# Sample states of a Mamba-2 scan: masking B and stacking both groups, or masking the weighed x and going group by group

**Profile.** How to read it: one execution, slowest core, us unless ns; L and a number is a source line. 1 busy time by engine, 2 the same in 40 slices (tenths; PEclk the granted TensorE clock), 3 DMA queues, 4 the chain that set the end, 5 groups by cost and what they waited for, 6 DMA issues and landing times.

```text
span 3389.2 us, 49710 instructions
## 1 busy us (share of the span) xinstructions
PE 3175.1 (94%) x19290; PEld 2596.5 (77%) x19290; DVE 1871.5 (55%) x3006; ACT 1210.4 (36%) x2294; POOL 656.1 (19%) x663
## 2 busy tenths in 40 slices
PE   7899999888899999999999998998798999999997
PEld 4455467557799999999854554775498999999996
DVE  5579784425754433434464996734366543434346
ACT  4256714352521221212243666244434221212223
POOL 0000000020043433324200000001202433324331
PEclk9899999898999999999999999998899999999998
DMA  4111105344011111111121111241710111111111
GB/s 141 48 31 35 39 24 159 96 139 116 13 35 53 35 53 50 35 53 35 63 52 42 37 36 31 87 140 46 223 31 25 35 54 50 35 53 35 56 36 69
DMA packets 168246, 205.74 MB, mean 61 GB/s; under 512 B 61185, under 2 KB 136258, under 8 KB 166850
## 3 DMA queue, kind: packets, MB, share of 16 engines
q1 hardware_dynamic: 155330, 194.08, 19.2%
q10 hardware_dynamic: 12672, 8.39, 0.9%
HBM read 189.33 MB, written 13.08 MB: 60 GB/s over the span
## 4 chain that ended last, share of the span: by engine, by line
PE 75%; DVE 8%; issue 8%; ACT 4%; SPq 2%; DMA 2%; POOL 0%; DVEq 0%; ACTq 0%; POOLq 0%; PEldq 0%
PE PS L800 46%; PE PS L781 9%; PE PS L813 2%; PE PS L882 2%; SPq L455 2%; PE PS L914 2%; DVE MIX L1789 1%; ACT X L1416 1%; PE PS L1010 1%; PE PS L840 1%; PE PS L975 1%; DMA RING<-cache_k 1%; PE PS L1165 1%; PE PS L1076 1%; ACT WORK_parts L1414 1%
## 5 line engine op out<-in xcount | busy, mean ns | idle before, releaser
L800 PE MATMUL PS<-WORK_parts,WHIGH_parts 128*128 128x352 f32 x3936 | 807.3, 326 | 18.9 <-DVE MIX_parts L2330 10.5
L800 PEld LDWEIGHTS PS<-WORK_parts,WHIGH_parts 128*128 128x128 f32 x3936 | 669.6, 190 | 22.8 <-issue 22.8
L800 PE MATMUL PS<-WORK_parts,RING_parts 128*128 128x352 f32 x3024 | 655.9, 325 | 0.0
L781 PE MATMUL PS<-X,RING 128*128 128x512 f32 (+1 forms) x1824 | 591.1, 487 | 7.0 <-DVE WORK L1807 5.2
L781 PEld LDWEIGHTS PS<-X,RING 128*128 128x128 f32 x1824 | 299.5, 191 | 298.5 <-issue 296.3
L800 PEld LDWEIGHTS PS<-WORK_parts,RING_parts 128*128 128x128 f32 x3024 | 520.5, 189 | 0.0
L1789 DVE SCALAR_TENSOR_TENSOR WORK<-WORK,VEC 128x1072 f32<-128x1072 f32 (+1 forms) x236 | 466.6, 1977 | 8.4
L1365 ACT ACTIVATE WORK<-PS 128x32 f32<-128x32 f32 (+8 forms) x444 | 192.4, 491 | 762.8 <-PE PS L800 566.8
L519 POOL TENSOR_TENSOR RING_parts<-RING,WHIGH_parts 128x1024 fp32r<-128x1024 f32 (+2 forms) x184 | 373.1, 2027 | 429.6 <-ACT WHIGH_parts L1365 425.5
L800 PE MATMUL PS<-X_parts,WHIGH_parts 128*128 128x352 f32 x2016 | 436.8, 325 | 0.0
L1787 DVE TENSOR_SCALAR WORK<-WORK,VEC 128x1072 f32<-128x1072 f32 (+1 forms) x90 | 70.3, 781 | 517.1 <-ACT WORK L1365 517.1
(11 more groups left out here) (343 smaller groups left out, 3833.7 us busy)
## 6 DMA issues: line engine op xcount, KB each, us to landing
RING<-w_up SPq DMA_DIRECT2D x88, 512.0 KB, 3.5
RING<-cache_k SPq DMA_DIRECT2D x256, 128.0 KB, 2.2
RING<-cache_v SPq DMA_DIRECT2D x200, 128.0 KB, 2.7
RING<-w_in SPq DMA_DIRECT2D x46, 512.0 KB, 3.5
RING<-w_down SPq DMA_DIRECT2D x80, 256.0 KB, 2.6
RING<-cache_v ACTq DMA_DIRECT2D x56, 128.0 KB, 3.3
RING<-cache_kidx SPq DMA_DIRECT2D x192, 32.0 KB, 1.7
WORK<-w_out SPq DMA_DIRECT2D x12, 512.0 KB, 6.2
```

The source lines that it names most:

```text
L781: mm = pe.matmul(job_psum(n, w, first=first), stationary(k), moving(k)[:, first:first + w], start=k == 0, stop=k == k_tiles - 1)
L800: mm = pe.matmul(thirds(n)[:, third, :], a, x[:, third * THIRD:(third + 1) * THIRD], start=k == 0 and part == 0, stop=k == tiles - 1 and p ...
```

**Starting point.**

| what | value |
|---|---|
| time, median of three | 3393.57 us (3391.02 to 3394.84) |
| profiled execution, own time | 3391.02 us |
| its span in the profile | 3389.2 us |
| PE busy | 3175.1 us (94%) |
| DVE busy | 1871.5 us (55%) |
| ACT busy | 1210.4 us (36%) |
| mean granted TensorE clock | 0.971 |
| granted clock, 636 to 638 us | 1.00 |
| granted clock, 640 to 643.5 us | 0.50 |
| granted clock, 655 to 658 us | 0.50 |
| granted clock, 661 to 665 us | 1.00 |

**Computes.**

```python
# x: 8 heads of 64; bm, cm: 2 groups of 64 states, 4 heads each; h: state of each sample and head
cum = jnp.cumsum(dac, axis=1)
cb = jnp.einsum('bthn,bshn->btsh', cc, bc) * decay
y = jnp.einsum('btsh,bshp->bthp', cb, xc)
y = y + jnp.einsum('bthn,bhpn->bthp', cc, h) * jnp.exp(cum)[..., None]
last = cum[:, -1]
w_s = jnp.exp(last[:, None, :] - cum)
h = h * jnp.exp(last)[:, :, None, None] + jnp.einsum('bshn,bshp->bhpn', bc * w_s[..., None], xc)
```

**Modification.** CE of the ninth chunk is computed as for the others, by one operation without zeros. The products with the sample states go group by group: 64 matmul calls of 64 rows and 4 columns for 32 calls of 128 rows and 8 columns, with a semaphore between the groups. B is not masked; XW is, for one sample at a time into one of two buffers (XWB, in the place of DEC), and PE follows sample by sample. The masking comes behind the YT operations and the gating of MIX. The decay of HS comes behind the last of PE's matmuls instead of beside them.

```diff
-        B_BY_SAMPLE = DEC
+        XWB = DEC.rearrange("p a b -> p (a b)").rearrange("p (a b) -> p a b", a=2)
...
+                            else:
+                                for b in range(DEC_BATCH):
+                                    mm = pe.matmul(y(h)[:, b * DEC_SEQ:(b + 1) * DEC_SEQ], HS[gr, b, j, :],
+                                                   CE[gr, j, b * DEC_SEQ:(b + 1) * DEC_SEQ], start=False,
+                                                   stop=b == DEC_BATCH - 1, skip_group_check=True)
                         return mm
-                    def from_sample_states():
-
-                        for b in range(DEC_BATCH):
-                            t = slice(b * DEC_SEQ, (b + 1) * DEC_SEQ)
-                            for j in range(4):
-                                both = bank(5, 512, slice(j % 2 * 64, j % 2 * 64 + 64)).rearrange("p (g x) -> p g x", g=2)
-                                mm = pe.matmul(both[:, :, j // 2 * P:j // 2 * P + NS][:, :, t], HS[:, b, j, :],
-                                               CE[:, j, 0:2 * NS].rearrange("p (g t) -> p g t", g=2)[:, :, t],
-                                               start=False, stop=b == DEC_BATCH - 1, skip_group_check=True)
-                        return mm
+                    if last:
+                        pe.wait_ge(ssm_loaded, 16)
+                    from_state(0).then_inc(ssd["first_group"], 1)
                     if not last:
-                        from_state(0).then_inc(ssd["first_group"], 1)
...
+                    pe.wait_ge(ssd["first_group"], 2 * ch + 2)
+                    from_state(1).then_inc(ssd["y"], 1)
+                    if last:
                         for b in range(DEC_BATCH):
-                            if b == DEC_BATCH - 2:
-                                pe.wait_ge(ssd["masked"], 2)
+                            pe.wait_ge(ssd["masked"], b + 1)
                             for g in range(2):
                                 gr = slice(g * 64, g * 64 + 64)
                                 mm = pe.matmul(bank(2 + b // 2, 512, gr)[:, (b % 2) * 256:(b % 2) * 256 + 256],
-                                               B_BY_SAMPLE[rows, b, gr], XW[rows, 4 * g:4 * g + 4, :], start=True, stop=True)
-                        mm.then_inc(ssd["h"], 1)
+                                               BTOK[rows, gr], XWB[rows, b % 2, g * 256:(g + 1) * 256],
+                                               start=True, stop=True)
+                            mm.then_inc(ssd["h"], 1)
...
-                        for g in range(2):
-                            gr = slice(g * 64, g * 64 + 64)
-                            dve.memset(CE[gr, :, (1 - g) * L:(2 - g) * L], 0.0)
-                            ins = dve.tensor_tensor(CE[gr, :, g * L:(g + 1) * L], XBC[gr, 5, cols].unsqueeze(1).broadcast_to([64, 4, L]),
-                                                    E2[gr, :, 0:L], ALU.mult)
-                        ins.then_inc(ssd["weighed"], 1)
+                    dve.tensor_tensor(CE[:, :, 0:L], XBC[:, 5, cols].unsqueeze(1).broadcast_to([P, 4, L]),
+                                      E2[:, :, 0:L], ALU.mult).then_inc(ssd["weighed"], 1)
...
-                    else:
-                        dve.tensor_tensor(B_BY_SAMPLE[rows, :, :], BTOK[rows, :].unsqueeze(1).broadcast_to([L, DEC_BATCH, P]),
-                                          c("bsel", NS).unsqueeze(2).broadcast_to([L, DEC_BATCH, P]), ALU.mult
-                                          ).then_inc(ssd["masked"], 1)
...
-                    if last:
-                        for j in range(4):
-                            e = E2[:, j, 0:NS].rearrange("p (b t) -> p b t", t=DEC_SEQ)[:, :, DEC_SEQ - 1:DEC_SEQ]
-                            ins = dve.tensor_tensor(HS[:, :, j, :], HS[:, :, j, :],
-                                                    e.broadcast_to([P, DEC_BATCH, HEAD]), ALU.mult)
-                            if j == 0:
-                                ins.then_inc(ssd["masked"], 1)
                     y = MIX[:, 0:4, cols]
                     gated = step.mark(dve.tensor_tensor(y, y, YT[:, :, 0:L], ALU.mult))
...
-                        step.wait(gated)
-                        dve.wait_ge(ssd["h"], 1)
+                        for b in range(DEC_BATCH):
+                            if b >= 2:
+                                dve.wait_ge(ssd["h"], b - 1)
+                            dve.tensor_scalar(XWB[rows, b % 2, :], XW[rows, :, :].rearrange("p h d -> p (h d)"),
+                                              c("bsel", NS)[:, b:b + 1], None, ALU.mult).then_inc(ssd["masked"], 1)
+                        dve.wait_ge(ssd["h"], DEC_BATCH)
+                        for j in range(4):
+                            e = E2[:, j, 0:NS].rearrange("p (b t) -> p b t", t=DEC_SEQ)[:, :, DEC_SEQ - 1:DEC_SEQ]
+                            ins = dve.tensor_tensor(HS[:, :, j, :], HS[:, :, j, :],
+                                                    e.broadcast_to([P, DEC_BATCH, HEAD]), ALU.mult)
+                        step.then_wait(ins)
                         dve.tensor_tensor(HS[:, :, :, :].rearrange("p b j d -> p (b j d)"),
                                           HS[:, :, :, :].rearrange("p b j d -> p (b j d)"), bank(2, 2048), ALU.add
                                           ).then_inc(ssd["state"], 1)
```

More of the change, by code:

```diff
@@ L1129, in close_chunk @@
                             pe.matmul(bank(1, 256, gr), BTOK[:, gr], XW[:, 4 * g:4 * g + 4, :], start=True, stop=True)
-                        pe.wait_ge(ssd["first_group"], 2 * ch + 2)
-                        from_state(1).then_inc(ssd["y"], 1)
-                    else:
-                        pe.wait_ge(ssm_loaded, 16)
-                        from_sample_states().then_inc(ssd["y"], 1)
-                        pe.wait_ge(ssd["masked"], 1)
+                    pe.wait_ge(ssd["first_group"], 2 * ch + 2)
+                    from_state(1).then_inc(ssd["y"], 1)
+                    if last:
                         for b in range(DEC_BATCH):
-                            if b == DEC_BATCH - 2:
-                                pe.wait_ge(ssd["masked"], 2)
+                            pe.wait_ge(ssd["masked"], b + 1)
                             for g in range(2):
```

**Outcome.** The kernel now needs 0.67% more time.

The changed kernel took 3418.38 us, the median of four runs (3408.66 to 3422.05), and the kernel before 3394.2 us: +24.2 us between the medians, a ratio of 1.0067 with a 95% interval of 1.005 to 1.0084. Three more of its runs took 3415.64 to 3420.1 us. Slower, as forecast, but outside the stated 3400 to 3414 us. Timed again on another chip, five rounds of both in turn, the ratio was 1.0041 (1.0026 to 1.0056), with medians of 3427.15 and 3410.66 us. A ratio is an estimate over all the runs and not the quotient of the medians.

The account below looks back on a forecast made before the run. PE and DVE were taken to work in turns before a barrier, so added time reaches the end. Per layer 3.8 - 0.6 + 0.4 + 0.2 + 2.6 = 6.4 us, 12.8 for two: 3406.4 us, between 3400 and 3414.

Parts of the forecast that it names:

- The place: Tail of the chunk stage, ninth chunk, in each of two layers: nearly every added microsecond was to reach the end.
- The state products double from 3.59 us: Ninth chunk's products with the sample states: 64 calls instead of 32 at 0.056 us a record, +3.6 us a layer.
- The hand-over between the groups, 0.2 us: Between the two groups of state products: the hand-over was to add about 0.2 us a layer.
- the run of sixteen records into one half: State products: 16 records in a row into one column half could make each dearer than 0.056 us; no size given.
- CE by one operation, -0.6: CE of the ninth chunk: one product instead of two memsets and two products, -0.6 us a layer.
- +0.4 us ahead of the first state matmul: Before the state matmuls: YT operations, gating and first XWB replace building B_BY_SAMPLE (1.22 us), +0.4 us a layer.
- The state matmuls keep 7.1 us: State matmuls: 0.89 us a sample against an estimated 0.8 for XWB with its hand-overs, so 7.1 us stays.
- The 0.2 us set aside for more waits: State matmuls: extra waits of the sample-by-sample masking may cost 0.2 us a layer.
- The decay of HS is no longer hidden, +2.6: After the state matmuls: four HS products, 2.50 us, formerly hidden beneath them, now come behind, +2.6 us a layer.
- The clock could come back over a long busy stretch and undo the loss: State products and matmuls: 2.4 GHz might return, leaving about 1 us a layer, 3396 us; no separate chance given.

Follow-up runs that it names:

- first pair of traces: Traces of the kernel before and of the changed kernel, taken ahead of the repeat on one chip; whole spans 3389.2 and 3409.3 us.
- second trace of the changed kernel: The changed kernel as it is, run again on one chip with the kernel before: ratio 1.0041, medians 3427.15 and 3410.66 us; span of this trace 3425.4 us.

**Why the forecast had the direction right and the size wrong.**

**The main cause.** The changed kernel multiplies the 8 sample states of one head one after another, and all of one head's results go to the same half, 64 columns, of the array. Each matmul call shows as two records in the trace, so sixteen records in a row go to one half. At 1.2 GHz such records start one by one, 0.107 us apart. Where the calls alternate between the halves, as in the kernel before, two records start together (0.007 us apart) every 0.107 us. So a record took 0.056 us on average before (3.59 us for 64) and 0.091 after (11.63 us for 128). With nothing but the two loops exchanged, the changed kernel's products fell to 7.22 us; with nothing but the loops exchanged, those of the kernel before rose from 3.59 to 5.79 us. Of the +8.04 us in each layer, 4.4 is the order, 3.4 the doubled number of calls and 0.2 the hand-over between the groups. From the first state product to the end of the stage the change added 10.7 us in each layer by the traces: 8.0 with the products and CE changed alone, 2.7 with the rest of the change alone. In device time the first made the kernel 1.0038 times slower (1.0024 to 1.0051), the second 1.0008 times (0.9995 to 1.0021).

The Trainium skill, "TensorEngine Tiling (Array Packing)", "Key Properties", says that different tiles of the array can load weights and multiply in parallel. The trace agrees: in the same microsecond, from 640 to 641 us, 22 records were under way where the halves alternated and 11 where they didn't. The Trainium skill, "TensorE: Matmul & The Clock Gate", "The mechanism", has weight loads overlap running matmuls only where the row group differs. The traces differ: every call of a group has the same rows, and still the loads were busy for 10.85 us and the matmuls for 10.94 us of the same 11 us, and the order over the column halves, with the same rows, moved the products by 4.4 us. So here the measurement decides. The Trainium skill, "TensorE: Matmul & The Clock Gate", "LDWEIGHTS (loading the stationary operand)", has the load's time go by columns and not by rows. The trace agrees: alternating, a record with 64 rows cost 0.056 us, as one with 128 rows did.

Point by point:

- *The place: the last chunk's tail, once in each of two layers, on the path to the barrier.* Right. The scan stage grew by 10.2 to 10.8 us in each layer, and in the first pair of traces that was all the growth there was (21.3 us in the two stages, 20.1 in the whole span).
- *The state products double from 3.59 us, since a record's 0.056 us is loading and issue.* This step failed, and it is the one that carries the error: +3.8 us a layer with the hand-over was forecast and +8.04 measured. That the rows and columns of these calls don't matter was right. But 0.056 us was never the price of one record: it was half of the 0.107 us in which two records, one in each half, ran side by side, and the new order took the second one away for most of the time. The starts of single records in the trace of the kernel before show the pairs. The forecast named the run of sixteen records into one half as a way to a dearer record, and gave it no number in the sum.
- *The hand-over between the groups, 0.2 us.* Right: the records on its two sides start 0.30 us apart, and the run of records inside a group 0.107 or less, so +0.2.
- *CE by one operation, -0.6.* Right: one operation of 0.27 us stands in place of the four from 637.98 to 638.83 us, -0.58.
- *+0.4 us ahead of the first state matmul.* Nearly: +0.22, since the multiplication by the mask took 0.47 us and not the estimated 0.6.
- *The state matmuls keep 7.1 us, since two buffers hide the masking.* Right: 7.09 us. For each sample the masking took 0.48 us, then 0.38 us of waiting, within 0.85 to 0.86 us. The 0.2 us set aside for more waits did not show.
- *The decay of HS is no longer hidden, +2.6.* Right: +2.46 by the trace.
- *The clock could come back over a long busy stretch and undo the loss.* It didn't: the granted clock was 0.50 from 640 to 651 us with PE busy in 10.94 of 11 us, and 0.50 from 653 to 660.

With the measured terms the sum of one layer is 8.04 - 0.58 + 0.22 + 2.46 = 10.1 us, 20.3 for two, against 12.8 forecast and 20.6 to 21.3 read from the stages. The whole agrees with that in one set of runs and not in the other: +24.2 us between the medians first (ratio 1.0067, 1.005 to 1.0084, or 17 to 29 us), then 14 us on another chip (1.0041, 1.0026 to 1.0056, or 9 to 19 us). These 14 us are near the forecast 12.8, and that is luck: the two scan stages of the trace from that chip grew by 20.6 us all the same. What made up for the difference is open. The kernel before alone ran from 3391 to 3421 us over the chips and runs, and its stages outside the scan vary by several microseconds without the change.

Open also is what the calls of one head share that keeps their records apart. The half of the array and the half of the PSUM partitions that takes the results go together in this kernel, and no run separated them. Exchanging the loops also changes the order in which the states are read; that records run in pairs around each change of half in the changed kernel, and nowhere else among its state products, speaks for the halves, but is no experiment on its own.

**What to carry to other kernels.**

Where many small matmuls follow each other, try the loop order in which neighbouring calls go to different parts of the array: here the order alone was worth 4.4 of 11.6 us, with the same calls and data. Before a mean cost of a record is multiplied, look at the starts of single records: a mean of 0.056 us was two at a time every 0.107 us, and the new order kept only one of the two. And keep work of another engine that nobody waits for beside the matmuls: moving 2.50 us of decay behind them cost 2.46 us.

**What the runs showed of the hardware that was not expected.**

- Small fp32 matmuls of 64 weight columns at 1.2 GHz: records that go to one column half start 0.107 us apart; with the halves alternating from call to call, two start every 0.107 us. Over a whole group that is 0.056 us a record against 0.090 to 0.091 with sixteen in a row in one half, with 64 rows and 4 columns as with 128 rows and 8. At the 2.4 GHz level, from 639.80 to 640.45 us in the second trace of the changed kernel, records in one half started 0.058 us apart.
- The granted clock stayed at 0.50 from 640 to 651 us with PE busy in 10.94 of 11 us, and through the 7 us of state matmuls. PE then idled for 5 us and ran matmuls again from 665 us, and from 671 to 675 us the clock was 1.00. In the second trace of the changed kernel the clock was 1.00 from 639.80 to 640.45 us and 0.60 on average from 640 to 643 us, and the same products took 10.99 us instead of 11.63.
- The same kernel, the one before, had medians of 3394.2, 3412.73 and 3410.66 us in three sets of runs, while its scan stages were 147.5 to 148.2 us in both of its traces.
